# GpSimd takes two sample products and three state decays of the sequence part

**Profile.** How to read it: one execution, slowest core, us unless ns; L and a number is a source line. 1 busy time by engine, 2 the same in 40 slices (tenths; PEclk the granted TensorE clock), 3 DMA queues, 4 the chain that set the end, 5 groups by cost and what they waited for, 6 DMA issues and landing times.

```text
span 1993.1 us, 44653 instructions
## 1 busy us (share of the span) xinstructions
PE 1874.8 (94%) x18996; PEld 1705.7 (86%) x18996; DVE 1254.0 (63%) x2189; ACT 937.3 (47%) x1840; POOL 76.7 (4%) x155
## 2 busy tenths in 40 slices
PE   5999989989999898899999999899899999889998
PEld 4899978878888787788998999788799888679997
DVE  3555356776456775778546654567764586769953
ACT  3334455544466534433445444654554764353343
POOL 0000000121000200000000000001200011000000
PEclk8999999999999988999999999999999998889999
DMA  8878756556565565699775666645554545369873
GB/s 260 243 209 230 210 166 182 156 152 169 142 181 149 154 160 118 197 288 280 202 204 157 181 181 179 174 143 144 149 135 108 149 119 154 92 150 272 246 199 109
DMA packets 556516, 353.32 MB, mean 177 GB/s; under 512 B 19620, under 2 KB 515270, under 8 KB 555022
## 3 DMA queue, kind: packets, MB, share of 16 engines
q1 hardware_dynamic: 490634, 302.74, 54.1%
q10 hardware_dynamic: 60756, 38.81, 7.4%
q0 software_dynamic: 4928, 8.92, 1.8%
HBM read 332.27 MB, written 18.50 MB: 176 GB/s over the span
## 4 chain that ended last, share of the span: by engine, by line
PE 75%; DVE 10%; DMA 7%; ACT 4%; issue 3%; POOL 1%; SPq 0%; ACTq 0%; DVEq 0%; POOLq 0%
PE bank L903 73%; DMA ring<-in_w_ada 3%; DMA ring<-in_ffn_up 3%; PE bank L652 2%; DVE ring_r L725 2%; DVE far L1979 1%; ACT w_hi_r L717 1%; DVE big L1979 1%; POOL far L628 1%; DVE y L1979 1%; DVE h L1982 1%; DMA far<-t_blocks 1%; DVE big L609 1%; DVE big L608 1%; DVE h_r L1982 1%
## 5 line engine op out<-in xcount | busy, mean ns | idle before, releaser
L903 PE MATMUL bank<-big_r,w_hi_r 128*128 128x264 f32 x4160 | 1072.5, 292 | 47.4 <-DVE h_r L1982 23.0
L903 PE MATMUL bank<-big_r,ring_r 128*128 128x264 f32 (+1 forms) x3456 | 989.5, 286 | 0.0
L903 PEld LDWEIGHTS bank<-big_r,w_hi_r 128*128 128x128 f32 x4160 | 743.3, 190 | 109.1 <-issue 85.7
L903 PE MATMUL bank<-h_r,w_hi_r 128*128 128x264 f32 x2752 | 792.1, 288 | 0.0
L725 DVE TENSOR_TENSOR ring_r<-ring,w_hi_r 128x1024 fp32r<-128x1024 f32 (+2 forms) x440 | 523.8, 1195 | 377.2 <-ACT w_hi_r L717 373.5
L717 ACT CAST w_hi_r<-ring 128x1024 fp32r<-128x1024 f32 (+2 forms) x440 | 452.2, 1028 | 449.4 <-PE bank L903 204.4
L903 PEld LDWEIGHTS bank<-big_r,ring_r 128*128 128x128 f32 (+1 forms) x3456 | 657.6, 190 | 1.0
L903 PEld LDWEIGHTS bank<-h_r,w_hi_r 128*128 128x128 f32 x2752 | 525.3, 191 | 1.6 <-issue 0.5
L903 PE MATMUL bank<-ring,c 128*32 128x256 f32 x1152 | 94.2, 407 | 16.4 <-DMA ring<-in_w_ada 14.3
L903 PE MATMUL bank<-big,far 64*64 64x64 f32 (+2 forms) x1440 | 103.3, 254 | 0.0
L903 PEld LDWEIGHTS bank<-big,far 64*64 64x64 f32 (+1 forms) x1440 | 86.6, 139 | 9.3 <-issue 8.8
(11 more groups left out here) (300 smaller groups left out, 1882.2 us busy)
## 6 DMA issues: line engine op xcount, KB each, us to landing
ring<-in_ffn_up SPq DMA_DIRECT2D x176, 512.0 KB, 4.8
ring<-in_w_in SPq DMA_DIRECT2D x148, 512.0 KB, 3.9
ring<-in_w_ada SPq DMA_DIRECT2D x144, 512.0 KB, 4.5
ring<-in_ffn_down SPq DMA_DIRECT2D x64, 512.0 KB, 4.3
far<-in_state_gdn_ssm ACTq DMA_DIRECT2D x28, 512.0 KB, 6.6
ring<-in_ffn_down SPq DMA_DIRECT2D x32, 384.0 KB, 3.5
ring<-in_w_out SPq DMA_DIRECT2D x16, 512.0 KB, 4.7
out_sample_gdn_ssm<-far ACTq DMA_DIRECT2D x16, 512.0 KB, 5.8
```

What stands on the lines that cost most here:

```text
L903: return pe.matmul(out, lhsT, rhs, start=start, stop=stop)
```

**Starting point.**

| What | us |
|---|---|
| median of 3 runs | 2004.17 |
| lowest to highest | 2004.17 to 2007.18 |
| the profiled execution's own time | 1994.78 |
| its span in the profile | 1993.1 |
| TensorE matmul busy in it | 1874.8 (94%) |
| VectorE busy | 1254.0 (63%) |
| GpSimd busy | 76.7 (4%) |
| sequence part, 726 to 742 us: TensorE / VectorE busy of 16.00 | 12.85 / 15.55 |
| the same of the second layer, 1694 to 1709 us, of 15.00 | 12.04 / 14.62 |

**Reference program.**

```python
# gated delta rule, one chunk: state S is (head, 128 keys, 128 values), 8 heads
def step(S, inp):
    q_c, k_c, u_c, w_c, a_c, gl_c = inp
    v_new = u_c - jnp.einsum('bhcd,bhde->bhce', w_c, S)
    o = jnp.einsum('bhcd,bhde->bhce', q_c, S) + jnp.einsum('bhcs,bhse->bhce', a_c, v_new)
    S = S * jnp.exp(gl_c)[..., None, None] + jnp.einsum('bhcd,bhce->bhde', k_c, v_new)
    return S, o

# RWKV-7, one step: state S is (8 samples, 16 heads, 64 values, 64 keys)
def rwkv7_step(S, inp):
    r, w, k, v, kk, b = inp
    sa = jnp.einsum('bhvk,bhk->bhv', S, -kk)
    S = S * w[:, :, None, :] + sa[..., None] * b[:, :, None, :] + v[..., None] * k[:, :, None, :]
    y = jnp.einsum('bhvk,bhk->bhv', S, r)
    return S, y
```

**Patch.** GpSimd does the two 128x2048 products and the three decays of a layer, behind the load of the samples' state. VectorE's two reductions wait for the products, and its addition of each update waits for the decay. The second product waits for the first reduction, since both use `samp_u`. The decays wait as before for the state and for the output that still reads the other buffer.

```diff
@@ -875,6 +875,14 @@
 
                 @block.gpsimd
                 def _(pool):
+                    def decayed(pool, c):
+
+                        if c > 1:
+                            pool.wait_ge(gc_y.sem, gc_y.at(c))
+                        end = c * C + C - 1
+                        pool.tensor_tensor(g_states[c % 2][:, :, :], g_states[(c - 1) % 2][:, :, :], bc(g_eg[:, :, end], HD_B),
+                                           ALU.mult).then_inc(pool_done.sem, pool_done.one())
+
                     def load_read(q):
                         for g in range(2):
                             rows = I["state_rwkv_wkv"][l].rearrange("b (j g) v k -> g (b j) (v k)", g=2)[g]
@@ -896,6 +904,17 @@
                     for g in range(2):
                         rows = I["state_rwkv_wkv"][l].rearrange("b (j g) v k -> g (b j) (v k)", g=2)[g]
                         pool.dma_start(samp_seen[64 * g:64 * g + 64, :, :].rearrange("p v k -> p (v k)"), rows[:, 2048:4096]).then_inc(samp_in[0].sem, samp_in[0].one())
+                    pool.wait_ge(gw_pe.sem, gw_pe.at(2 + NC))
+                    pool.wait_ge(read_done.sem, read_done.at(READS))
+                    pool.wait_ge(samp_in[0].sem, samp_in[0].at(6))
+                    for n, row in enumerate((svt[:, 1, :], ssm_t[:, 0, :])):
+                        if n:
+                            pool.wait_ge(read_done.sem, read_done.at(READS + 1))
+                        pool.tensor_tensor(samp_u, samp_seen, bm(row, 32), ALU.mult).then_inc(pool_done.sem, pool_done.one())
+                        pool.wait_ge(gc_s.sem, gc_s.at(n + 1))
+                        decayed(pool, n + 1)
+                    pool.wait_ge(gc_s.sem, gc_s.at(NC - 1))
+                    decayed(pool, NC - 1)
 
                 @block.tensor
                 def _(pe):
@@ -2328,12 +2347,10 @@
 
                     def sample_step(s):
                         cols = slice(NPR, T)
-                        if s < 2:
-                            if s == 0:
-                                dve.wait_ge(samp_in[0].sem, samp_in[0].next(dve, 2))
-                            settle(tt(samp_u, samp_seen, bm((svt[:, 1, :], ssm_t[:, 0, :])[s], 32)))
                         if 2 <= s < 4:
-                            settle(dve.tensor_reduce(ssm[:, s - 2, 32:64], samp_u, AX_X, ALU.add))
+                            dve.wait_ge(pool_done.sem, from_pool(2 * s - 4))
+                            dve.tensor_reduce(ssm[:, s - 2, 32:64], samp_u, AX_X, ALU.add).then_inc(read_done.sem, read_done.one())
+                            dve.wait_ge(read_done.sem, read_done.all())
                         if s == 9:
                             v_t = svt[:, 4, :]
                             settle(stt(ssm_t[:, 1, :], ssm[:, 0, :], ssm_c[:, 0:1], ssm[:, 1, :], ALU.mult, ALU.subtract))
@@ -2450,12 +2467,8 @@
                             i = stt(yrow[:, e, :], banks[2][:, e * P:(e + 1) * P], sc_r[:, 2, e:e + 1], yrow[:, e, :], ALU.mult, ALU.add)
                         i.then_inc(yr_ready.sem, yr_ready.one())
 
-                    def decayed(c):
-
-                        if c > 1:
-                            dve.wait_ge(gc_y.sem, gc_y.at(c))
-                        end = c * C + C - 1
-                        tt(g_states[c % 2][:, :, :], g_states[(c - 1) % 2][:, :, :], bc(g_eg[:, :, end], HD_B))
+                    def from_pool(n):
+                        return pool_done.nth(3 + 5 * l + n + 1)
 
                     for c in range(NC):
                         st_new = g_states[c % 2]
@@ -2479,6 +2492,8 @@
                             for done_c in (NC - 1, NC):
                                 post_low(done_c)
                         dve.wait_ge(gc_sp.sem, gc_sp.at(c + 1))
+                        if c:
+                            dve.wait_ge(pool_done.sem, from_pool((1, 3, 4)[c - 1]))
                         for g in range(2):
                             st = st_new[:, 4 * g:4 * g + 4, :]
                             new = banks[5 + g][:, :].rearrange("p (n v) -> p n v", n=4)
@@ -2486,21 +2501,15 @@
                         i.then_inc(gc_s.sem, gc_s.one())
                         dve.wait_ge(gc_s.sem, gc_s.all())
                         if c == 0:
-                            decayed(1)
                             dve.wait_ge(gw_pe.sem, gw_pe.at(2 + NC))
                             conditioning(ADA_FFN, ADA_MIX)
                             gate_of(1)
                             scales(2)
                             gate_of(2)
-                        if c < 2:
-                            sample_step(c)
-                        if c == 1:
-                            decayed(2)
                         if 0 < c < NC - 1:
                             post(c - 1)
                         if c == NC - 2:
                             post_low(c - 2)
-                            decayed(NC - 1)
                     w_s, kk_s, b_s, k_s, v_s, r_s = (svt[:, n, :] for n in range(6))
 
                     def state_piece(t):
```

**After the run.** The edit hardly moved the run time (+0.33%).

The changed kernel is slower: 2004.99 us as the median of 20 runs, beside 1997.25 us for 20 runs of the kernel before. The ratio is 1.0033, with a 95% interval of 1.0018 to 1.0049; on 1997.25 us that is 6.6 us more, between 3.6 and 9.8; the medians themselves lie 7.7 us apart. One of the 20 runs of the kernel before, at 6931.75 us, stands far from all others and is not in the ratio.

The account below looks back on a forecast made before the run. The gain was bounded by TensorE working without a gap: 1.7 us a layer, 2000.8 us. Scaling held by GpSimd makes the addition 2.9 us late, 5.8 us in two layers: 2010.0 us, taken as 2009, range 2000 to 2014.

Parts of the forecast that it names:

- the sum itself: In the sequence part, the addition for chunk 2 starts 2.9 us late, 5.8 us in two layers: 2010.0 us.
- the collision on which the forecast rested: VectorE operations with two SBUF inputs and GpSimd ones reading SBUF exclude each other for a whole instruction; held for likelier.
- bounded at 1.7 us a layer: Additions start when TensorE is done, 1.1 us earlier in chunk 2, about 0.6 in chunk 1; 3.4 us in two layers.
- the slow half: GpSimd's times, bounded by its fills: 1.7 to 5.2 us a product, 0.9 to 2.6 a decay, the longer expected.
- 2.9 us late in each layer: Chunk 2's addition starts at 744.0 us, after scaling operations of 2.04 us that wait for GpSimd's decay until 742.0.
- The rival: Both engines overlap freely and TensorE waits no more: 2000.8 us, or less with its clock; chance of faster 0.25.

**Why the prediction was right.**

The direction and the size were right: slower, 4.8 us forecast over the earlier median (the sum itself gave 5.8) and 6.6 measured over the runs beside it. The 2009 us stood on a median of 3 runs, 2004.17 us; from the 1997.25 us of 20 runs the same forecast would have been 2002 to 2003 us, beside 2004.99 measured. The main cause of the loss is the collision on which the forecast rested: a GpSimd multiplication that reads SBUF and a VectorE instruction with two SBUF inputs don't run together, and the one that comes second waits for the whole of the other. The number that shows it: with GpSimd only filling the same buffers, for longer and under the same waits, the modulation operation took 0.46 us again in place of 2.65 and the scaling operation 0.75 in place of 3.87, the addition to the values of chunk 2 came 14.5 us after the first state copy in place of 17.6, and the kernel stood at 0.9987 of the kernel before in place of 1.0033, with intervals that don't meet. That run multiplies nothing, so it shows what the multiplying beside VectorE costs and not what a correct kernel would gain. The same 14.5 us came out with all five multiplications on GpSimd when VectorE's modulation and scaling operations were moved behind that addition, so the multiplications come early enough where they collide with nothing.

This agrees with the Trainium skill (SBUF — State Buffer, "Who interferes with whom"), which states an exclusive lock for these two kinds, and none against a GpSimd instruction that only writes; here a 0.23 us modulation operation took 1.83 behind a decay.

Point by point:

- The gain was said to be bounded at 1.7 us a layer, since TensorE works without a gap once the addition comes on time. With GpSimd only filling, the time from the first state copy to that addition fell by 1.3 to 1.5 us, near the bound; a gap of 0.8 us stayed, in which the addition itself runs.
- GpSimd was said to need up to 5.2 us for a product and 0.9 to 2.6 for a decay, in the slow half. It took 4.60 and 1.9 to 2.4. The Trainium skill (GPSIMD Engine Reference, "Elementwise — side-by-side cycle accounting") gives 4497 ns for an addition of two operands of 2048 columns; the trace agrees within 3%.
- The addition to the values was said to be 2.9 us late in each layer. It was 1.6 us late. This term was mis-sized, for two reasons. GpSimd was taken at its longest, so the second decay ended 0.5 us sooner than in the sum. And all three scaling operations were put behind the second decay; in fact the first one, held by the product, got in as soon as the product ended, ahead of the decay (which took 2.35 us in place of 1.91), and only the second was held again, which made 0.8 us.
- The modulation operations, which also read two SBUF tiles, were left out of the sum. Held by the first product and the first decay they took 2.65 and 1.83 us in place of 0.45 and 0.23. That is 3.8 us more, while the product and the decay that left VectorE had taken 3.5, so already the addition of chunk 1 came 0.3 us later than before.
- The total came out right all the same, and that is luck: a second term, TensorE's clock, was left out of the sum. Two times 1.6 us are 3.2 us, half of the 6.6. TensorE waited 3.1 us ahead of the next chunk's products in place of 1.9, and in the profiled executions the stretches behind these gaps took 1.05 and 4.75 us more, at granted clocks of 0.60 and 0.67 where the kernel before had 0.67 and 1.00. That the clock fell there is shown for one execution of each kernel. Of the other executions the record has only the mean granted clock: 0.9659 over the 20 of the changed kernel, 0.9676 over 58 of the kernel before, those timed beside the experiments on two chips. Over 2005 us this difference is worth 3.4 us, an estimate from these means (0.4 to 6.4 with their scatter) which takes all time at a low clock for lost time. It would fill the other half. In which part of the kernel the clock was lower the means don't tell, so that the wider gap is the cause is likely and not shown.
- The rival, that both engines overlap freely and the kernel gains up to 3.4 us, falls with the stretched durations.

A further point weakens the reason for the change itself. In the kernel before, with its multiplications all on VectorE, moving only the modulation operations and one scaling behind the addition brought that addition just as far forward (14.5 us), and the kernel with GpSimd in that order timed alike: 1.0011 and 1.0013 of the kernel before, neither told from it. The 1.5 us won there came back as a gap of 1.6 to 2.2 us ahead of the third chunk's products, where it had been 0.4, with a lower clock behind it in three of four layers. That suggests that the later hand-overs, and not this one addition, set the pace; GpSimd's help could not be measured as a gain in that order either. That order was not free of the collision, though: the third decay on GpSimd held a scaling operation so that it took 2.50 us in place of 0.75, and with this the gap of 2.2 us in place of 1.6 fits. An order in which none of the five multiplications meets a two-input operation was not run, so what GpSimd could give at best stays open.

**What to carry to other kernels.**

Before work goes from VectorE to GpSimd, look at what VectorE would do meanwhile: in these runs two-input operations on SBUF tiles waited for each GpSimd multiplication that had begun clearly ahead of them (up to 3.1 us), while copies from PSUM and additions of PSUM to SBUF ran beside it at their usual 1.3 us. Check this again after each move: here, once the operations in the way of the first two decays had been moved, the third decay met scaling operations that it had missed before. Such a wait hides in the duration of the held instruction, so compare the mean durations of groups that the change did not touch. And when a chain alternates between two engines, follow a gain to the next hand-over: here moving work out of one wait made the next one, and a gap in TensorE's work may also cost clock.

**What the runs showed of the hardware that was not expected.**

The exclusion also hits GpSimd, which the prediction's sum did not count: with the decays alone on GpSimd, one that was issued during a product on VectorE took 3.40 us in place of 1.91. A short instruction is held as well; one of 72 columns waited for 1.6 us, seven times its own length. Which of two comes first can't be read from starts that lie close together: a scaling operation that began 0.04 us before a decay waited for it (2.50 us in place of 0.75), while one that began 0.15 us before another decay took its usual 0.75 us and the decay took 2.37. TensorE's clock did not follow the length of its gap ahead of the next chunk alone: it fell behind gaps of 3.1 and 2.75 us, in both layers, behind one of two gaps of 1.87 us, and not behind one of 2.27 us, in single executions of three kernels and of the kernel before. A fill of 128x2048 on GpSimd took 1.8 us and held nothing.
